# Norm weights as 40 rows of 128, spread by TensorE, and two more deep slots

### What does this kernel compute?

```python
def rmsnorm(x, g):
    y = x * lax.rsqrt(jnp.mean(x * x, axis=-1, keepdims=True) + EPS)
    return y * g

for i in range(DEPTH):
    g = norm_g[i]
    x = x + 0.5 * rmsnorm(swiglu(rmsnorm(x, g[0]), ...), g[1])
    x = x + rmsnorm(mixer(rmsnorm(x, g[2])), g[3])
    x = x + 0.5 * rmsnorm(swiglu(rmsnorm(x, g[4]), ...), g[5])
return x
```

### What was edited?

The norm weights of the five boundaries are no longer loaded as five tiles of 128x1024. One load at the start brings them as 40 rows of 128 (20 KB). Ahead of each boundary TensorE multiplies a column of the identity, repeated over 128 columns, with these rows, eight times, which leaves the 1024 weights on every partition in two PSUM banks that are free there. ScalarE copies the two banks to `tb` and `tc`, and VectorE multiplies into the same tiles. The 2x128x1024 of `gains` become two deep slots, so DEEP is 30 instead of 28, and they are filled first.

```diff
+GAIN_BANK = ((7, 4), (2, 4), (2, 4), (2, 4), (2, 4))
...
+FIRST_LAP = [(room, n) for room in (GAIN_ROOM, EARLY_ROOM) for n in range(2)]
...
-            gains = sb("gains", [P, 2, D], F32, own)
+            deep_gain = sb("deep_gain", [P, 2, UNIT], F32, own)
...
+        gain_rows = sb("gain_rows", [len(POST) * KT, P])
...
+            sp.dma_start(gain_rows[:, :], gains_d[0, :, :].rearrange("n (k c) -> (n k) c", c=P)).then_inc(gain_landed, 16)
...
-            def load_gain(p):
-
-                if p >= 2:
-                    sp.wait_ge(x_ready, QUARTERS * (p - 1))
-                sp.dma_start(gains[:, p % 2, :], gains_d[:, p, :]).then_inc(gain_landed[p % 2], 16)
...
-                    load_lap(0, 2)
-                    load_gain(0)
-                    load_gain(1)
+                    load_lap(0, 4)
...
             for u in range(B_DEEP + DEEP, B_END):
-                if u == B_F[1] + FFN_UNITS // 2:
-                    load_gain(2)
-                if u == B_W + W_OUT:
-                    load_gain(3)
-                if u == B_F[2] + FFN_UNITS // 2:
-                    load_gain(4)
                 load_unit(u, stream[u - B_M])
...
                     if u == M_OUT + 2:
                         og_round(2)
-
+                        keep_gains(0)
+            def keep_gains(p):
+                act.wait_ge(gain_spread, p + 1)
+                if p:
+                    act.wait_ge(x_ready, QUARTERS * p)
+                act.activation(tb[:, :], ps[:, GAIN_BANK[p][0], :], ACT.Copy)
+                act.activation(tc[:, :], ps[:, GAIN_BANK[p][1], :], ACT.Copy).then_inc(gain_kept, 1)
...
                         tok_round(f, NC - 1)
+                        keep_gains((1, 2, 4)[f])
...
                 for u in range(W_OUT + 3, W_UNITS - HELD_ACT[3]):
                     split_after(ub + u)
+                    if u == W_OUT + 4:
+                        keep_gains(3)
...
-                dve.tensor_tensor((tb, tc)[h][own, :], src, gains[own, p % 2, h * WIDE:(h + 1) * WIDE],
-                                  ALU.mult).then_inc(y_gained, 1)
+                dve.tensor_tensor((tb, tc)[h][own, :], src, (tb, tc)[h][own, :], ALU.mult).then_inc(y_gained, 1)
...
                     if k == 2:
                         og_turn(2)
+                        spread_gains(0)
...
+            def spread_gains(p):
+                pe.wait_ge(gain_landed, 16)
+                for k in range(KT):
+                    row = ident[0:len(POST) * KT, p * KT + k:p * KT + k + 1].to_broadcast([len(POST) * KT, P])
+                    at = k % (KT // 2) * P
+                    ins = pe.matmul(ps[:, GAIN_BANK[p][k // (KT // 2)], at:at + P], row, gain_rows[:, :], start=True, stop=True)
+                ins.then_inc(gain_spread, 1)
...
                     tok_project(f, c, GATE_AT[c], 2 + c % 2, last and f == OWN_FFN)
+                    if last:
+                        spread_gains((1, 2, 4)[f])
...
                     pe.wait_ge(att_lo, k // 4 + 1)
+                    if k == 4:
+                        spread_gains(3)
                     out_unit(ub + W_OUT + k, k, AT)
```

More of the change, by code:

```diff
@@ L193 @@
 NEVER = 2.0 ** 100
-EARLY_ROOM, X_ROOM, X_HI_ROOM, X_LO_ROOM, SPARE, KEYS_ROOM, DECAY_ROOM, RAW_ROOM = range(8)
-FIRST_LAP = [(EARLY_ROOM, n) for n in range(2)]
+GAIN_ROOM, EARLY_ROOM, X_ROOM, X_HI_ROOM, X_LO_ROOM, SPARE, KEYS_ROOM, DECAY_ROOM, RAW_ROOM = range(9)
+FIRST_LAP = [(room, n) for room in (GAIN_ROOM, EARLY_ROOM) for n in range(2)]
 FIRST_LAP += [(X_ROOM, n) for n in range(RING)]
@@ L366, in build @@
         window_landed = sem("window_landed")
-        gain_landed = [sem(f"gain_landed{p}") for p in range(2)]
+        gain_landed = sem("gain_landed")
+        gain_spread = sem("gain_spread")
+        gain_kept = sem("gain_kept")
         x_landed = [sem(f"x_landed{k}") for k in range(KT)]
@@ L496, in slot_of @@
             room, n = FIRST_LAP[r]
-            home = (deep_mix, deep_x, deep_x_hi, deep_x_lo, spare, deep_mix, deep_mix, raw)[room]
+            home = (deep_gain, deep_mix, deep_x, deep_x_hi, deep_x_lo, spare, deep_mix, deep_mix, raw)[room]
             return home[:, n, :], deep_landed[r], landed_before[r] + 16 * ((u - B_DEEP) // DEEP + 1)
@@ L568, in load_unit @@
                     room, n = FIRST_LAP[u - B_DEEP]
-                    if room == EARLY_ROOM:
+                    if room in (GAIN_ROOM, EARLY_ROOM):
                         sp.wait_ge(unit_used, B_M)
@@ L614, in _ @@
                     sp.dma_start(pads[:, :, :], pads_d).then_inc(pads_landed, 16)
-                    load_lap(0, 2)
-                    load_gain(0)
-                    load_gain(1)
+                    load_lap(0, 4)
                 if u == B_M + M_V0 + 2:
-                    load_lap(2, 6)
+                    load_lap(4, 8)
                 if u == B_M + M_O[1]:
-                    load_lap(6, 8)
+                    load_lap(8, 10)
                 if u == B_M + M_V1[3]:
-                    load_lap(8, 10)
+                    load_lap(10, 12)
                 if u == B_M + M_OUT + 1:
-                    load_lap(10, 12)
+                    load_lap(12, 14)
                 if u == B_M + M_OUT + 6:
-                    load_lap(12, 14)
+                    load_lap(14, 16)
                 if u == B_M + M_OUT + 7:
-                    load_lap(14, 20)
+                    load_lap(16, 22)
                 load_unit(u, stream[IN_STREAM[u - B_M]])
-            load_lap(20, DEEP)
+            load_lap(22, DEEP)
             for u in range(B_DEEP + DEEP, B_END):
-                if u == B_F[1] + FFN_UNITS // 2:
-                    load_gain(2)
-                if u == B_W + W_OUT:
-                    load_gain(3)
-                if u == B_F[2] + FFN_UNITS // 2:
-                    load_gain(4)
                 load_unit(u, stream[u - B_M])
@@ L1482, in last_boundary @@
                 p = len(POST) - 1
-                dve.wait_ge(gain_landed[p % 2], 16 * (p // 2 + 1))
+                dve.wait_ge(gain_kept, p + 1)
                 add_lo(0, 0, 2 * NC, y_folded)
```

### What does the profiler show before the change?

The page is one execution under the profiler, slowest core; times in us unless marked ns, Lnnn a source line. Parts: engine busy times, 40 slices in busy tenths (PEclk is TensorE's granted clock), DMA queues, the critical chain, the costliest instruction groups (busy, mean ns, idle before and its releaser), DMA issues.

```text
span 846.3 us, 9658 instructions; the slowest of 8 cores (843.2 to 846.3 us)
## 1 busy us (share of the span) xinstructions
PE 802.7 (95%) x3623; PEld 646.8 (76%) x3623; DVE 554.2 (65%) x694; ACT 467.6 (55%) x659; POOL 4.2 (0%) x20
## 2 busy tenths in 40 slices
PE   5999999999999999979999998999899998879995
PEld 4888888888888888868988886888688887656662
DVE  4575444444443222248795578999889998688886
ACT  5452222222223222334549368888798888777865
POOL 0000000000000000000000001000000000000000
PEclk9999999999999999999999999999999999989998
DMA  7523233323334233342647978999999999999992
GB/s 205 174 76 102 97 100 100 100 99 100 100 87 118 88 96 110 100 141 85 206 168 206 286 233 258 323 336 321 336 319 335 320 330 316 335 321 333 330 318 72
DMA packets 50799, 170.95 MB, mean 202 GB/s; under 512 B 5432, under 2 KB 8760, under 8 KB 50752
## 3 DMA queue, kind: packets, MB, share of 16 engines
q1 hardware_dynamic: 50752, 170.33, 63.1%
HBM read 170.05 MB, written 0.26 MB: 201 GB/s over the span
## 4 chain that ended last, share of the span: by engine, by line
PE 86%; DVE 6%; ACT 3%; DMA 3%; issue 1%; SPq 0%; DVEq 0%; ACTq 0%
PE ps L1661 77%; PE ps L1667 3%; DMA deep_x_lo<-stream 2%; DVE w_lo L1138 2%; PE ps L1962 2%; ACT w_hi L709 1%; PE ps L1774 1%; PE ps L1980 1%; DVE xt L1470 1%; DMA consts<-consts_in 1%; PE ps L1788 1%; DVE tail_lo L1138 1%; DVE xs_lo L1510 0%; DVE fold L1532 0%; ACT b_p L1060 0%
## 5 line engine op out<-in xcount | busy, mean ns | idle before, releaser
L1138 DVE TENSOR_TENSOR w_lo<-raw,w_hi 128x1024 fp32r<-128x1024 f32 (+1 forms) x113 | 133.7, 1203 | 82.7 <-ACT w_hi L709 81.7
L1661 PE MATMUL ps<-x_hi,w_hi 128*128 128x512 f32 (+1 forms) x416 | 160.4, 386 | 12.4 <-DVE x_lo L1165 12.3
L1661 PE MATMUL ps<-x_hi,w_lo 128*128 128x512 f32 (+1 forms) x416 | 159.7, 384 | 0.0
L1661 PE MATMUL ps<-x_lo,w_hi 128*128 128x512 f32 (+1 forms) x416 | 159.5, 383 | 0.0
L709 ACT ACTIVATE w_hi<-raw 128x1024 fp32r<-128x1024 f32 (+1 forms) x113 | 114.8, 1041 | 77.8 <-PE ps L1661 73.0
L1661 PEld LDWEIGHTS ps<-x_hi,w_hi 128*128 128x128 f32 x416 | 79.1, 190 | 28.1 <-issue 12.9
L1661 PEld LDWEIGHTS ps<-x_lo,w_hi 128*128 128x128 f32 x416 | 79.2, 190 | 15.4
L1661 PEld LDWEIGHTS ps<-x_hi,w_lo 128*128 128x128 f32 x416 | 79.2, 191 | 15.2
L1661 PE MATMUL ps<-w_hi,xs_hi 128*128 128x512 f32 (+1 forms) x180 | 72.9, 405 | 4.1 <-DVE xs_lo L1510 2.3
L1661 PE MATMUL ps<-w_hi,xs_lo 128*128 128x512 f32 (+1 forms) x180 | 70.4, 391 | 0.0
L1219 DVE TENSOR_TENSOR tb<-ps,rs 128x512 f32<-128x512 f32 x22 | 15.2, 689 | 84.2 <-PE ps L1661 84.2
(11 more groups left out here) (277 smaller groups left out, 1438.4 us busy)
## 6 DMA issues: line engine op xcount, KB each, us to landing
raw<-stream SPq DMA_DIRECT2D x69, 512.0 KB, 8.4
deep_mix<-stream SPq DMA_DIRECT2D x54, 512.0 KB, 18.5
raw<-gate_up SPq DMA_DIRECT2D x41, 512.0 KB, 4.2
deep_x<-stream SPq DMA_DIRECT2D x36, 512.0 KB, 18.5
deep_x_hi<-stream SPq DMA_DIRECT2D x36, 512.0 KB, 18.5
deep_x_lo<-stream SPq DMA_DIRECT2D x36, 512.0 KB, 18.6
spare<-stream SPq DMA_DIRECT2D x18, 512.0 KB, 18.5
raw<-down SPq DMA_DIRECT2D x16, 512.0 KB, 3.7
```

The source lines that it names most:

```text
L1138: dve.tensor_tensor(lo[:, at, cols], src[:, cols], hi[:, at, cols].bitcast(F32), ALU.subtract).then_inc(lo_split, 1)
L1661: ins = pe.matmul(dst, lhs, rhs, start=start and n == 0, stop=stop and n == 2)
```

### How long did it take before?

| | before |
|---|---|
| device time, median of 3 (lowest to highest) | 851.31 us (849.32 to 920.18) |
| the profiled execution's own time, and its span | 848.14 us, 846.3 us |
| PE busy / weight loads | 802.7 us (95%) / 646.8 us |
| DVE / ACT busy | 554.2 us (65%) / 467.6 us (55%) |
| moved by DMA | 170.95 MB, mean 202 GB/s |
| chain that ended last | PE 86%, DVE 6%, ACT 3%, DMA 3% |
| GB/s in the last 40ths | 335 320 330 316 335 321 333 330 318 72 |

### What was expected?

TensorE was taken to bound the kernel from the mixer's end to about 820 us. Terms -2.5 + 4.4 + 2.0 made about +4 us on 849 to 850 us; forecast 853.5 us, range 847.5 to 858.5 us.

### Did it help?

Slower: a run takes 0.92% more time than it did.

| | before | after |
|---|---|---|
| device time, median | 850.64 us | 858.13 us (857.2 to 858.39) |
| ratio after / before, 95% interval | | 1.0092 [1.0076, 1.0109] |
| the profiled execution's own time, and its span | 848.14 us, 846.3 us | 858.35 us, 856.6 us |
| PE busy, matmuls | 802.7 us, 3623 | 816.8 us, 3703 |
| moved by DMA | 170.95 MB | 168.35 MB |

A forecast was written before the change was run, and what follows sets the result against it.

The forecast's parts named there:

- The spread as TensorE time: Behind the last projections of the three SwiGLUs: each spread costs TensorE 1.8 us unhidden, 5.4 us less about 1 us.
- Hidden behind the mixers: At boundaries behind mixers: TensorE waits for splits anyway; ScalarE pays for spread and copies, 1.5 us at one, 0.5 us at the other.
- The step that failed outright: At the ends of the three SwiGLUs: only the spreads were charged, 3 x 1.8 us less about 1 us.
- The last SwiGLU: In the last stretch: earlier landings save 2.5 us; the 1.8 us spread loses about 1 us by filling the h_tok wait.
- the earlier landings: In the tail: the last units land some 8 us earlier, of which 2.5 us was counted as gain.
- The rival on the other side: Last stretch: late landings set it, 8 us come through, earlier spreads are absorbed; about 846 us, no separate chance given.

### Why was the prediction right on the direction and inside its range, and what it left out?

Main cause. The changed kernel is slower for three reasons. Its spreads (eight matmuls ahead of each of the five boundaries between sub-layers, where the norm weights are multiplied in) are TensorE time on a path that TensorE sets. ScalarE's copies lengthen the chain of its instructions that ends in the squares which open a boundary, and that chain had 0.15 us of slack. And TensorE's clock falls behind the first boundary, where it hardly ever did before. Both kernels measured in one series differ by 12.6 us (858.0 against 845.4 us): 1.9 us up to the first boundary, 4.5 us in the SwiGLU behind it, 3.0 us in the next one, 1.3 us in the attention mixer and 2.0 us in the last SwiGLU. About 1.6 us of the 4.5 us is the clock, and the rest is matmuls and copies.

The parts were also timed singly. With neither spreads nor copies the kernel took 845.0 us; with all spreads and no copies 853.1 us, 8.1 us more; with the copies and an eighth of each spread 849.3 us, 4.3 us more. That these sum to 12.4 us is partly luck, as the clock falls at different places in each. With all spreads and no copies it doesn't fall behind the second boundary in seven of eight cores, which saves 1.5 us there. With the copies the slowest core sets the time, and 3.7 of the 4.3 us are in the three cores where the clock fell more.

In the first comparison only some 8 us of the 12.6 showed, because there the kernel before received its last weight units late and was itself 3.7 us slower in the last SwiGLU.

Point by point:

- The spread as TensorE time. I priced it at 1.8 us from four float32 matmuls in 0.91 us; it measures 1.98 us, and there are five. The mechanism was right and the size 10% low.
- Hidden behind the mixers. I took the spread as free for TensorE there and ScalarE as the payer, 1.5 us at the first mixer and 0.5 us at attention. Measured +1.85 and +1.3 us, of which the spreads alone make 1.44 and 0.77 us. So TensorE's waits hide only part of a spread. At attention the rest (0.5 us) comes only with both together: with the copies and an eighth of each spread it took 40.8 us, as with neither; why isn't settled. This step failed in its split and was 1.2 us short.
- The step that failed outright: for the SwiGLUs the sum had the spread only (3 x 1.8 us less 1 us). The second of them costs 3.0 us, with a granted clock of 0.94 behind its opening boundary before and after: about 2 us of spread and 1 us that the two copies add. From the last rounding of the hidden layer to the second square ScalarE needed 5.47 us before, and was idle for 0.15 us of it. Two copies of 1.1 us together can't fit; with them the way is 6.20 us. I had priced the copies at 0.61 us each and then charged them only at the mixers.
- What the prediction didn't have at all: the clock. The first of these SwiGLUs costs 4.5 us, 1.5 us more than the second. Behind the first boundary (500 to 530 us) the granted clock is 1.00 in all eight cores before and 0.94 in all eight after. For a few microseconds TensorE runs at 1.2 in place of 2.4 GHz. The kernel before shows the price by itself: in its second profile the clock fell there in one core, which took 99.2 us for this SwiGLU against 97.6 us in the other seven.
- The last SwiGLU. I gave the earlier landings 2.5 us and charged the spread 0.8 us. The stretch went from 94.97 to 93.30 us, so the net was right (-1.7 us), but by luck, from two larger terms: the earlier landings are worth 3.7 us and the spread with its copies costs 2.0 us. At equal clock it is about the same: where 0.94 was granted from 745 to 775 us the changed kernel took 92.0 us and the kernel before, with punctual landings, 89.8 to 90.1 us.
- The rival on the other side, that late landings and not TensorE set the whole last stretch and 8 us come through, would have given 846 us. Three kernels with punctual landings (the one with neither spreads nor copies, the kernel before without its last three loads, and the kernel before in the later series) all have 91.3 us in that stretch. So at most 3.7 us was ever there.

The sum came to 853.5 us and the measured 858.1 us lies at the edge of the range given (847.5 to 858.5 us): the missing terms, copies in the SwiGLUs (about 2 us), clock (1.5 us) and mixers (1.2 us), all have the same sign. The change was forecast at +4 us. Where the kernel before got its units in time it was 12.6 us, three times as much, so that the first comparison came nearer is owed to the late landings in its series.

How the clock fall shows. TensorE's timeline at the first boundary, before:

```profile
511.35 0.83 PE L1932 MATMUL ps<-ident,xt 128*128 128x128 f32 x4 [1.82 <-DVE xt L1470]
512.72 0.47 PE L1661 MATMUL ps<-w_hi,xs_hi 128*128 128x512 f32 x1 [0.54 <-DVE xs_lo L1510]
513.03 0.39 PE L1661 MATMUL ps<-w_lo,xs_hi 128*128 128x512 f32 x1
```

and after:

```profile
514.47 0.83 PE L1941 MATMUL ps<-ident,xt 128*128 128x128 f32 x4 [1.82 <-DVE xt L1470]
515.85 0.77 PE L1661 MATMUL ps<-w_hi,xs_hi 128*128 128x512 f32 x1 [0.54 <-DVE xs_lo L1510]
516.41 0.63 PE L1661 MATMUL ps<-w_lo,xs_hi 128*128 128x512 f32 x1
```

The waits ahead of these matmuls are the same, 1.82 and 0.54 us. The matmuls take 0.63 us in place of 0.39, and start 0.43 in place of 0.23 us apart. Two short waits for splits (0.17 and 0.47 us) follow that the kernel before doesn't have, while one of 0.65 us that it has (for `xs_lo`) is gone.

How often the clock falls there depends on the kernel: in 0 and 1 of 8 cores in two profiles of the kernel before, 0 with neither spreads nor copies, 1 without the last three loads, 3 with the copies and an eighth of each spread, 8 with the spreads and no copies, and 8 in both profiles of the changed kernel. So the fall comes with the spreads. But it does not take their kind of work. The kernel before has no spread, and behind its second boundary (600 to 630 us) the granted clock is 0.94 in all eight cores; with the spreads and no copies it is 1.00 there in seven. What a spread also does is to move the boundary, by 1.4 us, against whatever the clock follows, and the copies move it by 0.6 us. That this shift decides is the reading that is left, but it is argued and not shown: no run moved the boundary without any matmul of a spread. The Trainium skill, "TensorE: Matmul & The Clock Gate", Part 1, says that the gate judges activity over a free-running window and that one kernel therefore shows different counts of slow matmuls from run to run. The mixed counts of 1 and 3 cores out of 8 agree with that.

### What carries over to other kernels?

Before moving work from a DMA queue to TensorE, ask who sets the pace in every stretch that the work enters: here 2.6 MB of loads whose removal alone was worth nothing in one series became 9.9 us of matmuls, which without the copies made the kernel 8.1 us longer. Charge every engine that the new route passes through, at every place, against the slack that its chain has there (idle time before its last instruction, here 0.15 us), not only at the places that look tight. And where a queue just keeps up, have the comparison in more than one series: in the series with 1.5 to 2% less DMA rate the relief was worth 3.7 us, and in the others nothing. Before two parts timed singly are added up, look at the granted clock of each core behind each boundary: here it moved single stretches by 1.5 us and more.

### What did the runs show of the hardware that I had not expected?

- The rate of the full DMA queues differed between series, 327 to 328 against 332 to 334 GB/s in the eight cores of the same kernel from 540 to 700 us, and the kernel's time with it, 850.6 against 845.4 us. The changed kernel took 858.1 and 858.0 us in the same two series, where its landings come earlier: its time didn't follow the rate.
- A float32 matmul of 128 columns over 40 rows, recorded as two instructions, takes 0.25 us a piece in a run of eight (1.98 us / 8), against 0.23 us for 128-column ones in the kernel before (0.91 us / 4); only 40 of 128 rows are used, and here that saved nothing.
- A change of ScalarE's function costs 1.28 us each time in every profile here. The Trainium skill, "ScalarE: Activation LUTs", section "What ACT_TABLE_LOAD costs", gives about 1283 ns for the load, which these traces bear out. At the SwiGLUs' ends this load stands in the same chain as the copies.
- A fall of the clock behind a boundary costs 1.5 to 1.6 us of a SwiGLU on 128 tokens. In the first one it is 1.6 us in the kernel before (99.2 against 97.6 us) and with the copies and an eighth of each spread (100.6 against 99.0 us), and in the second 1.5 us with the spreads and no copies (100.15 against 98.61 us), each time between cores of one execution.
- A change of 1.4 us in the time of a boundary can go with a fall gained at one boundary and a fall lost at the next: 0.94 in place of 1.00 behind the first and 1.00 in place of 0.94 behind the second, with the spreads and no copies.
